# Spatial gate's mixer: the mean of v first, spatial rows and products ahead of the output's slab splits

### What does this kernel compute?

```python
u, v = jnp.split(jax.nn.gelu(h @ w_in, approximate=False), 2, axis=-1)
mu = jnp.mean(vf, axis=-1, keepdims=True)
var = jnp.mean(jnp.square(vf - mu), axis=-1, keepdims=True)
v = (vf - mu) * lax.rsqrt(var + EPS) * ln_g + ln_b
v = v.reshape(B, n, 128, 8, 128)
w = jnp.where(causal[None], w_s, 0.0)
sv = jnp.einsum('gts,bnsgc->bntgc', w, v) + b_s.T[None, None, :, :, None]
y = u * sv.reshape(B, S, D_GATE)
return y @ w_o
```

### What was edited?

On VectorE the mean of v is worked out after the split of slab 5, ahead of the spatial rows `w_sum`; slabs 6 and 7 are split after v is normalised, and the output's slab 0 after three of the four products with u. On ScalarE the squares of v come ahead of slab 6. The splits of the activations, one call for all four quarters before, are now taken one by one: quarters 0 and 1 ahead of the last read-out of u and of the last product with u, quarters 2 and 3 behind them. The output's slab 1 is split last of all. TensorE's instructions stay as they are.

```diff
--- before.py
+++ after.py
@@ -635,16 +635,22 @@
 
         def split_dve(dve, n_act):
             for q in range(4):
-                dve.wait_ge(S("act_hi"), act_before(n_act) + q + 1)
-                dve.tensor_tensor(act_lo[:, 2 * q:2 * q + 2, :], act_f[:, 2 * q:2 * q + 2, :],
-                                  act_hi[:, 2 * q:2 * q + 2, :].bitcast(F32), ALU.subtract).then_inc(S("act_lo"), 1)
+                split_lo_of(dve, n_act, q)
+
+        def split_lo_of(dve, n_act, q):
+            dve.wait_ge(S("act_hi"), act_before(n_act) + q + 1)
+            dve.tensor_tensor(act_lo[:, 2 * q:2 * q + 2, :], act_f[:, 2 * q:2 * q + 2, :],
+                              act_hi[:, 2 * q:2 * q + 2, :].bitcast(F32), ALU.subtract).then_inc(S("act_lo"), 1)
 
         def split_act(act, n_act, n_f):
 
             for q in range(4):
-                act.wait_ge(S("act_f"), 8 * n_f + 2 * q + 2)
-                act.activation(act_hi[:, 2 * q:2 * q + 2, :], act_f[:, 2 * q:2 * q + 2, :], ACT.Copy)\
-                   .then_inc(S("act_hi"), 1)
+                split_hi_of(act, n_act, n_f, q)
+
+        def split_hi_of(act, n_act, n_f, q):
+            act.wait_ge(S("act_f"), 8 * n_f + 2 * q + 2)
+            act.activation(act_hi[:, 2 * q:2 * q + 2, :], act_f[:, 2 * q:2 * q + 2, :], ACT.Copy)\
+               .then_inc(S("act_hi"), 1)
 
         def xn(t):
 
@@ -2479,6 +2485,9 @@
             for j in range(8):
                 act.wait_ge(S("mix_used"), mix_uses(l, j))
                 bank = psum[:, 4 + (j if j < 4 else j % 2), :].rearrange("p (m t) -> p m t", m=2)
+                if j == 7:
+                    split_hi_of(act, act_index(l, 2), f_index(l), 0)
+                    split_hi_of(act, act_index(l, 2), f_index(l), 1)
                 if j < 4:
 
                     act.activation(v_b[:, 0, j * 256:(j + 1) * 256], bank[:, 0, :], ACT.Gelu, accum_out=v_part[:, j:j + 1])
@@ -2486,7 +2495,7 @@
                        .then_inc(S("proj_evac"), 1)
                 else:
                     act.activation(u_b[:, 2 * j - 8:2 * j - 6, :], bank, ACT.Gelu).then_inc(S("proj_evac"), 1)
-                if j < 5 and j in MIX_SPLIT:
+                if j < 2:
                     slab_hi(act, name, MIX_SPLIT[j])
                 if j == 3:
                     for t in range(NT):
@@ -2495,12 +2504,21 @@
                             act.wait_ge(S("v_sq"), t)
                         act.activation(vc_sq, v_b[:, t, :], ACT.Square, bias=v_mean[:, t:t + 1], accum_out=v_var[:, t:t + 1])\
                            .then_inc(S("v_sq"), 1)
-                if j in (6, 7):
-                    slab_hi(act, f"wo{l}", j - 6)
+                if j in (3, 4):
+                    slab_hi(act, name, MIX_SPLIT[j])
+                if j == 6:
+                    slab_hi(act, f"wo{l}", 0)
+            split_hi_of(act, act_index(l, 2), f_index(l), 2)
+            split_hi_of(act, act_index(l, 2), f_index(l), 3)
+            slab_hi(act, f"wo{l}", 1)
 
         def gmlp_pool(pool):
             pool.wait_ge(S("v_sq"), NT)
             rstd(pool, v_rstd, v_var, 1.0 / D, EPS, S("v_rstd"))
+
+        def gate_y(dve, i):
+            pair = slice(2 * i, 2 * i + 2)
+            dve.tensor_tensor(act_f[:, pair, :], act_f[:, pair, :], u_b[:, pair, :], ALU.mult).then_inc(S("act_f"), 2)
 
         def gmlp_dve(dve, l, done):
             name = f"mix{l}"
@@ -2508,22 +2526,21 @@
             dve.wait_ge(S("ws_turned"), 1)
             dve.tensor_tensor(ws_t, th_view(banks(2)), rep(mat("upto"), GROUPS), ALU.mult).then_inc(S("ws_t"), 1)
             slab_lo(dve, name, 5)
-            slab_lo(dve, name, 6)
+            dve.wait_ge(S("proj_evac"), proj_base(l) + 4)
+            done(dve.reduce_sum(v_mean, v_part.rearrange("p (t i) -> p t i", t=NT), AX))
+            dve.tensor_scalar(v_mean, v_mean, -1.0 / D, None, ALU.mult).then_inc(S("v_mean"), 1)
             dve.wait_ge(S("w_sums"), 1)
             dve.wait_ge(S("b_rows"), 16)
             for g in range(GROUPS):
                 gs = slice(g * P, (g + 1) * P)
                 dve.scalar_tensor_tensor(w_sum[:, gs], banks(0)[:, gs], col("ln_b", g), bs_b[:, gs], ALU.mult, ALU.add)\
                    .then_inc(S("w_part"), 1)
-            dve.wait_ge(S("proj_evac"), proj_base(l) + 4)
-            done(dve.reduce_sum(v_mean, v_part.rearrange("p (t i) -> p t i", t=NT), AX))
-            dve.tensor_scalar(v_mean, v_mean, -1.0 / D, None, ALU.mult).then_inc(S("v_mean"), 1)
-            slab_lo(dve, name, 7)
             dve.wait_ge(S("v_rstd"), 1)
             for t in range(NT):
                 dve.tensor_scalar(v_b[:, t, :], v_b[:, t, :], v_mean[:, t:t + 1], v_rstd[:, t:t + 1], ALU.add, ALU.mult)\
                    .then_inc(S("v_normed"), 1)
-            slab_lo(dve, f"wo{l}", 0)
+            slab_lo(dve, name, 6)
+            slab_lo(dve, name, 7)
             dve.wait_ge(S("w_part"), GROUPS)
             dve.wait_ge(S("spatial"), 2 * NT)
             for g in range(GROUPS):
@@ -2531,13 +2548,17 @@
                 y = act_f[:, g, :].rearrange("p (t n) -> p t n", t=NT)
                 last = dve.scalar_tensor_tensor(y, sv, col("ln_g", g), rep(w_sum[:, g * P:(g + 1) * P], NT), ALU.mult, ALU.add)
             done(last)
-            for i in range(4):
-                if i == 3:
-                    slab_lo(dve, f"wo{l}", 1)
-
+            for i in range(3):
                 dve.wait_ge(S("proj_evac"), proj_base(l) + 5 + i)
-                pair = slice(2 * i, 2 * i + 2)
-                dve.tensor_tensor(act_f[:, pair, :], act_f[:, pair, :], u_b[:, pair, :], ALU.mult).then_inc(S("act_f"), 2)
+                gate_y(dve, i)
+            slab_lo(dve, f"wo{l}", 0)
+            split_lo_of(dve, act_index(l, 2), 0)
+            split_lo_of(dve, act_index(l, 2), 1)
+            dve.wait_ge(S("proj_evac"), proj_base(l) + 8)
+            gate_y(dve, 3)
+            split_lo_of(dve, act_index(l, 2), 2)
+            split_lo_of(dve, act_index(l, 2), 3)
+            slab_lo(dve, f"wo{l}", 1)
 
 
         def row_load(pool, r):
@@ -2687,7 +2708,7 @@
                     gmlp_act(act, l)
                 else:
                     att_act(act, l)
-                split_act(act, act_index(l, 2), f_index(l))
+                    split_act(act, act_index(l, 2), f_index(l))
                 wo_act(act, l)
                 ff_act(act, 2 * l + 1)
             post_act(act, 3 * LAYERS - 1, 1)
@@ -2729,7 +2750,7 @@
                 else:
                     cols_dve(dve, l, done)
                     att_dve(dve, l, done)
-                split_dve(dve, act_index(l, 2))
+                    split_dve(dve, act_index(l, 2))
                 wo_dve(dve, l)
                 ff_dve(dve, 2 * l + 1)
             n = 3 * LAYERS - 1
```

### What does the profiler show before the change?

One profiled execution on the slowest core, in us unless ns is written; L12 is line 12 of the kernel. 1 busy time (PEld: TensorE's weight loads), 2 busy tenths in 40 slices (PEclk: granted clock), 3 DMA queues, 4 the chain that ended last, 5 costly groups with the idle time before them and its releaser, 6 DMA issues. The chain is left out here.

```text
span 2857.3 us, 35303 instructions
## 1 busy us (share of the span) xinstructions
PE 2749.0 (96%) x14506; PEld 2305.6 (81%) x14506; DVE 1597.7 (56%) x1821; ACT 1233.5 (43%) x1588; POOL 138.2 (5%) x227
## 2 busy tenths in 40 slices
PE   7988889999999999999998999999999999999998
PEld 6977877888788877888887888888878888896887
DVE  5884477776644535455554556455454554544544
ACT  3202256665534445344344435344453444445443
POOL 3000000000000100001000000000000010000000
PEclk9998989999999999999999999999999999999999
DMA  7532067887555435646544655554436555452652
GB/s 251 161 104 89 30 224 268 294 306 276 194 197 186 141 125 178 205 154 229 177 162 140 214 178 191 196 192 140 136 119 201 191 181 193 162 170 89 221 177 89
DMA packets 349485, 509.35 MB, mean 178 GB/s; under 512 B 14880, under 2 KB 295488, under 8 KB 349328
## 3 DMA queue, kind: packets, MB, share of 16 engines
q1 hardware_dynamic: 342960, 484.17, 50.4%
q0 software_dynamic: 5792, 20.78, 2.1%
q10 hardware_dynamic: 576, 2.20, 0.2%
HBM read 506.04 MB, written 1.05 MB: 177 GB/s over the span
## 5 line engine op out<-in xcount | busy, mean ns | idle before, releaser
L393 DVE TENSOR_TENSOR raw_r<-raw,whi 128x2048 fp32r<-128x2048 f32 x185 | 421.8, 2290 | 168.0 <-ACT whi L385 167.2
L833 ACT ACTIVATE h_hi<-psum 128x256 fp32r<-128x256 f32 x216 | 82.8, 383 | 758.1 <-PE psum L772 684.1
L385 ACT ACTIVATE whi<-raw 128x2048 fp32r<-128x2048 f32 x185 | 351.1, 1909 | 13.0 <-DMA raw<-in_w_up 7.4
L888 DVE TENSOR_TENSOR h_lo<-psum,h_hi 128x256 fp32r<-128x256 f32 x216 | 91.5, 423 | 439.0 <-ACT h_hi L833 439.0
L407 PE MATMUL psum<-place_lo,act_hi 128*128 128x512 f32 (+1 forms) x840 | 318.6, 379 | 0.0
L406 PE MATMUL psum<-whi,act_hi 128*128 128x512 f32 (+1 forms) x872 | 308.7, 354 | 5.4 <-DVE act_lo L639 4.3
L408 PE MATMUL psum<-whi,act_lo 128*128 128x512 f32 (+1 forms) x872 | 302.7, 347 | 0.0
L393 DVE TENSOR_TENSOR place_lo<-arena,place_hi 128x2048 fp32r<-128x2048 f32 x107 | 244.2, 2290 | 90.7 <-ACT place_hi L385 90.7
L407 PE MATMUL psum<-raw_r,act_hi 128*128 128x512 f32 (+1 forms) x808 | 284.2, 352 | 0.0
L406 PE MATMUL psum<-place_hi,act_hi 128*128 128x512 f32 (+1 forms) x592 | 234.1, 395 | 0.0
L408 PE MATMUL psum<-place_hi,act_lo 128*128 128x512 f32 (+1 forms) x592 | 228.6, 386 | 0.0
(11 more groups left out here) (537 smaller groups left out, 5820.6 us busy)
## 6 DMA issues: line engine op xcount, KB each, us to landing
arena<-in_ff_w_in SPq DMA_DIRECT2D x182, 512.0 KB, 5.0
raw<-in_ff_w_in SPq DMA_DIRECT2D x126, 512.0 KB, 4.8
arena<-in_ff_w_out SPq DMA_DIRECT2D x88, 512.0 KB, 4.5
raw<-in_ff_w_out SPq DMA_DIRECT2D x68, 512.0 KB, 4.4
wlo_f<-in_ff_w_in SPq DMA_DIRECT2D x44, 512.0 KB, 4.9
raw<-in_w_ada SPq DMA_DIRECT2D x20, 1024.0 KB, 5.2
raw<-in_w_gate SPq DMA_DIRECT2D x35, 512.0 KB, 4.4
raw<-in_w_up SPq DMA_DIRECT2D x35, 512.0 KB, 5.7
```

The source lines that it names most:

```text
L385: act.activation(hi, loaded, ACT.Copy).then_inc(S("slab_hi"), 1)
L393: dve.tensor_tensor(lo, loaded, hi.bitcast(F32), ALU.subtract).then_inc(S("slab_lo"), 1)
L833: act.activation(pair_of(turned_h[0], g), gate_up(g)[:, 0:256], ACT.Copy).then_inc(S("pass_turned_hi"), 1)
L888: dve.tensor_tensor(pair_of(turned_h[1], g), gate_up(g)[:, 0:256], pair_of(turned_h[0], g).bitcast(F32), ALU.subtract)\
```

### What were the times without the change?

| | before |
|---|---|
| median of 3 runs | 2860.33 us |
| profiled execution, its own time | 2859.13 us |
| its span in the profile | 2857.3 us |
| TensorE busy | 2749.0 us, 96% |
| VectorE busy | 1597.7 us, 56% |
| ScalarE busy | 1233.5 us, 43% |
| mean granted TensorE clock | 0.982 |
| one slab's high part, ScalarE (L385) | 1.91 us |
| one slab's low part, VectorE (L393) | 2.29 us |

### What happened to the run time?

The edit hardly moved the run time (-0.34%).

With the change the kernel takes 2853.76 us in the median of 10 runs (2848.47 to 2857.01), and the kernel before, run beside it, 2862.64 us (2856.72 to 2867.93). The ratio is 0.9966, with a 95% interval of 0.9955 to 0.9977. That is 8.9 us by the medians, and between 6.6 and 12.9 us by the interval.

The account below looks back on a forecast made before the run. TensorE was taken to bound the kernel, running out of work twice in the gate's mixer. The terms 4.8 + 2.6 + 4.6 gave about 12 us saved, predicting 2848.5 us, between 2843 and 2855.

Parts of the forecast that it names:

- First wait: TensorE's 4.8 us wait for normalised v ahead of the spatial products goes; those products take about 3.7 us, 2.6 less.
- Second wait: From the last input block to the end of the first token tile, 21.0 us shrinks to about 16.4: 4.6 won.
- The first low part of y: Ahead of the output projection, it comes 1.3 us after the last column block, 6.4 us sooner than the 7.7.
- the output's second slab: Split last, ready about 7.4 us after the last block; TensorE waits some 3 us between the first two output slabs.
- 2 us for its fall: In the mixer, the new short waits may lower the clock again, costing 2 us or so.
- Nothing given back: Behind the mixer TensorE is busy 25.00 of 25 us, so little of the gain should be given back.
- The way to end slower: Postponed output slab and its loads hold up the projection, low clock lasts through it: 2870 us; slower given 0.03.

### Why was the prediction right on the whole, and one term too large?

The forecast was 2848.5 us, between 2843 and 2855, and about 12 us saved. Measured were 2853.76 us, beside 2862.64 us before: 8.9 us saved (6.6 to 12.9). Of the 5.3 us by which the time itself was missed, 2.3 lie in the starting point: the forecast counted from 2860.33 us, the median of 3 runs, where 10 runs gave 2862.64. The trace, in which the mixer's own length doesn't depend on the scatter ahead of it, shows 10.7 us, from the last read-out of v to the last read-out of the output projection for the first 128 tokens (57.67 us before, 47.00 after). That is the mixer's length in what follows, read from one trace of each kernel.

**The main cause.** TensorE bounds the kernel around this mixer, and it ran out of work in it twice: 4.8 us ahead of the spatial products, which need v normalised, and 7.7 us ahead of the output projection, which needs y (u times the gated value) split into high and low parts. The change takes what TensorE waits for ahead of splits of weight slabs that it needs later. Its waits fell from 12.5 to 3.9 us, and the spatial products took 3.7 us instead of 6.3, at a granted clock of 1.00 instead of 0.55. With the reordering around v alone the mixer took 7.8 us less and the kernel 0.9975 of the time before (2855.95 us); with the splits of y alone the mixer took 4.1 us less and the kernel 0.9980 (2857.75 us). So both parts act, each on its own wait. By the traces the first is worth about twice the second; the kernel's times are too close to tell.

**First wait, 4.8 + 2.6 = 7.4 us: right in mechanism and size.** The forecast had the mean of v, its squares, the rstd and the normalisation done before TensorE ends block 5 of the input products, and the last two input slabs split just in time behind them. From the last read-out of v to that of block 6 it took 30.90 us before and 23.42 after, 7.5 less. v was normalised 11.9 us after the last read-out of v, where 12.1 had been forecast. That the size fits to 0.1 us is in part luck: in the kernel with y's splits alone, which waits the same 4.8 us, the clock stayed at 1.00 through the wait and this stretch took 30.09 us, so some 0.8 us of it hang on the moment at which the clock falls. What carries the gain isn't the early mean alone: with mean and squares early but slabs 6 and 7 split ahead of the normalisation, a wait of 2.4 us stayed and the mixer took 50.97 us, 4.0 of the 10.7 us lost.

**Second wait, 4.6 us: the term that was too large.** It measured 3.2 us. Two steps of it held. The first low part of y came 1.5 us after block 7, the last of the input products (forecast: 1.3), and the output's second slab, split last, was ready 7.35 us after it (forecast: 7.4) and made TensorE wait again, 2.4 us (forecast: some 3). ScalarE's rows give block 7's end, before and after:

```profile
1553.02 0.60 ACT L2488 ACTIVATE arena<-psum 128x512 f32<-128x512 f32 x1 [3.36 <-PE psum L408]
```

```profile
1550.93 1.15 ACT L652 ACTIVATE act_hi<-act_f 128x512 fp32r<-128x512 f32 x2 [3.36 <-PE psum L408]
```

From there to the last read-out of the first 128 tokens it took 21.0 us before, and 17.8 after where 16.4 had been forecast. Without the waits that is 13.9 us of work where the forecast had left 12.1, so the size of the work failed and not that of the waits. (Its end of block 7, 1545.2, should be 1545.6 by its own terms, 1553.0 less 7.4; nothing hangs on it.) The forecast took the clock to be full, and named 2 us for its fall without counting them in the sum. The clock did fall: over the 4.0 us from 1558.76 it was 0.66 and then 0.50 with TensorE busy throughout. That is 3.4 us at half rate, 1.7 us of work lost. The old wait of 7.7 us had cost about as much, 1.8 us, by these rows of the kernel before and the 0.3 us of work ahead of them:

```profile
1560.96:1562.96 2.00, 2.00 (x11) 2.00 (x11) 1.36 (x3) 1.99 (x3) 0.00 (x0) 0.50 0.03 8
1562.96:1564.96 2.00, 2.00 (x14) 2.00 (x14) 1.04 (x1) 2.00 (x2) 0.00 (x0) 0.68 0.59 187
```

So the second part shortened the waits by 3.8 us, from 7.7 to 3.9, and won 0.1 us back from the clock; 3.2 of these 3.9 us arrived. The missing 0.7 us go with splitting y piece by piece and not with the clock: counted at full clock, the work outside the waits is 11.5 us in the kernel before and 11.6 with v's part alone, but 12.2 with the whole change and 12.3 in the kernel of the next sentence. Short pauses while the pieces come in are the likely place (in the half microsecond from 1553.76 TensorE has 4 matmuls at a clock of 1.00, and 7 in that from 1563.76), but that is only argued. With the output's second slab split ahead of y's splits, the waits were 2.0 and 1.1 us, the clock stayed at 1.00, the work took those 12.3 us, near what the forecast had left for it, and the mixer took 44.57 us. By that trace the postponement of this slab cost 2.4 us, 0.8 in waits and 1.6 in clock; the kernel's times (2852.75 and 2853.76 us) don't resolve it. The 1.8 us between the trace's 10.7 and the medians' 8.9 lie within the interval of 6.6 to 12.9 us; that they are scatter isn't shown further.

**Nothing given back: right.** The forecast relied on TensorE being busy for all of the 25 us behind the mixer. From the last read-out of the output projection for the first 128 tokens to the end it took 1283.3 us before and 1283.4, 1283.1, 1283.0, 1283.1 and 1283.0 us in the five kernels with another order.

**The way to end slower** that the forecast named (the postponed output slab and the loads hold up the projection and the low clock lasts through it, 2870 us) began and did not last: the wait was 2.4 us and the low clock 3.4 us long, and from 1564.76 on the clock is 1.00, 4.0 us before the last read-out of the first 128 tokens. No wait for a load shows in it: TensorE's waits there end on VectorE's splits, and VectorE's on ScalarE's.

The Trainium skill ("TensorE: Matmul & The Clock Gate", section "What's actually happening") says that the array's clock is gated, half rate being the state of an engine that has been idle and activity what releases it. The traces agree in this: the granted clock was 0.50 when TensorE took up work after the wait of 7.7 us, and 1.00 again later, while it worked. After the wait of 1.5 us it was still 1.00.

### What carries over to other kernels?

Where one engine bounds a kernel, look in its waits for the operation that released it, and then at what stands ahead of that operation on the releasing engine without being needed for it: here a split of a weight slab (1 MB of weights, 2.29 us on VectorE) and the row sums of 2.16 us ahead of the mean of v, and another such split ahead of the normalisation of 1.53 us, whose result TensorE wanted first. Postponed work comes back as a wait where it is needed next, so put it where its engine would be idle: ScalarE was idle 3.4 us ahead of the end of the last input block, and the output slab that the change split last fitted there; on VectorE its 2.29 us reached past that end and held the first split of y up by 0.5 us, which the later wait more than gave back. And count the clock with each wait: behind two waits of 1.5 and 2.4 us the lower clock came in all three traces that have them, and cost 1.7 us in that of the change; with two of 2.0 and 1.1 us, in one trace, it did not come.

### What did the runs show of the hardware?

- The lower clock came with two waits of 1.5 and 2.4 us, neither of them long. With the whole change it set in after the second was over, while TensorE was busy (1.00 up to 1558.76, then 0.66 and 0.50). With y's splits alone, and with slabs 6 and 7 split ahead of the normalisation, it set in just ahead of the end of the second wait (0.74 and 0.81 in the 2 us around it, then 0.50). With waits of 2.0 and 1.1 us it didn't come at all in the one trace there is. The same wait of 4.8 us, in two kernels alike up to there, gave a clock of 0.84 in one trace and 1.00 in the other, and 0.8 us of difference in what followed. The Trainium skill ("TensorE: Matmul & The Clock Gate", section "What's actually happening") calls the window that the activity monitor watches free-running, not started anew with the kernel, so that the point of the change varies. The two traces of the wait of 4.8 us agree with it.
- The scatter between runs arises early. In the six traces the last read-out of v starts between 1516.36 and 1524.77 us, 8.4 us apart, though the work up to there is the same in all. The difference is there by 441 to 449 us, at a copy on ScalarE in the middle of the mixture of experts, and goes with the granted clock between 200 and 300 us: 0.91 in the three early ones, 0.88, 0.88 and 0.86 in the three late ones. That the clock is its cause isn't shown. Behind the mixer the six agree within 0.5 us in 1283. Against such scatter a change of a few us is read from marks inside the trace and not from the spans, which here differed by 5.1 us for a gain of 10.7.
